# A two-layer hybrid decoder step: the token scale of the mixer's first section taken at PSUM by VectorE, and layer 0's embedding gate fed from normed activations

### What does this kernel compute?

```python
for i in range(DEPTH):                                   # 2 layers, 264 tokens, width 1024
    n = rms_norm(h, norm_mix[i])
    z = n @ w_in[i]                                      # 1024 x 7168
    xa, ya, xb, g_post, g_pre, m_a, m_b = jnp.split(z, SPLIT_IDX, axis=-1)
    ua, ca_new = causal_dwconv(xa, ca0[i], conv_a_w[i])  # 4 taps
    ha, h_last = rg_lru(ua + conv_a_b[i], ...)
    out_a = (ha * jax.nn.gelu(ya)) @ w_a_out[i]
    ub, cb_new = causal_dwconv(g_pre * xb, cb0[i], conv_b_w[i])
    out_b = (g_post * ub) @ w_b_out[i]
    h = h + (jax.nn.sigmoid(m_a) * out_a + jax.nn.sigmoid(m_b) * out_b) @ w_o[i]
    n2 = rms_norm(h, norm_ffn[i])
    h = h + (swiglu(n2, ...) if i % 2 == 0 else moe_swiglu(n2, ...))
    e_i = p[i] @ w_ple_proj[i]
    h = h + jax.nn.sigmoid(rms_norm(h, norm_ple[i]) @ w_ple_gate[i]) * e_i
y = rms_norm(h, final_norm)
```

### What does the change do?

In the mixer's first section VectorE reads PSUM itself, scaled by rstd, and writes xa; ScalarE's evacuation of that section is gone, and the conv of a unit follows the evacuation of the next. In layer 0 the split of unit 3 moves from before the scale to between the scale and the norm. In the GELU the polynomial's multiply-add goes into one VectorE operation and the scale of Tanh. Layer 0's embedding gate becomes a norm-first matrix (ple_mid): its FFN's last add is followed by squares and the statistics matmuls, the projection, a norm into xn, and four units on xn, whose PSUM ScalarE evacuates through Tanh. Layer 1's gate (ple_end) stays early. The second buffer of hx is gone: ga holds it at each early place.

```diff
@@ PE
-            def ple(l, n, done=0):
-                projected(l, range(done, C))
-                early_stats()
-                if l:
-                    pe.wait_ge(sc_done, C)
-                early_matrix(n, HX_PLE[l], before_norm=True)
 ...
-            ple(0, N_PLE[0])
+            norm_stats()
+            projected(0, range(C))
+            matrix(N_PLE[0], xn, xn_ready, 4 * 2, before_norm=True)
@@ ACT, mixer
                 def first_tap(u):
-                    act.wait_ge(xa_scaled, SEC * l + u + 1)
+                    act.wait_ge(evac_done, n0 + u + 1)
 ...
                 for u in range(SEC):
                     if u == l == 0:
-                        evac(n0, xa[:, 0:2, 3:3 + T])
                         small_rows()
                         stats()
                         hi(n0 + LEAD)
+                    elif u < 2:
+                        hi(n0 + u + LEAD)
+                        if u == l == 1:
+                            stats()
+                        if u == 1:
+                            norm_hi()
+                            act.wait_ge(aux_done, AX_VEC)
                     else:
+                        first_tap(u - 2)
                         hi(n0 + u + LEAD)
-                    if u == l == 1:
-                        stats()
-                    if u > 0 or l:
-                        evac(n0 + u, xa[:, 2 * u:2 * u + 2, 3:3 + T])
-                    if u == 1:
-                        norm_hi()
-                        act.wait_ge(aux_done, AX_VEC)
-                    if u:
-                        first_tap(u - 1)
+                first_tap(SEC - 2)
 ...
-                        nc.scalar.activation(gx, gx, ACT.Tanh).then_inc(*tell())
+                        nc.scalar.activation(gx, gx, ACT.Tanh, scale=GELU_A * GELU_C).then_inc(*tell())
@@ ACT, gate of layer 0
+            def ple_mid(n):
+                stats()
+                projected(range(4))
+                norm_hi()
+                projected(range(4, C))
+                for u in range(SEC):
+                    hi(n + u + LEAD)
+                    if u:
+                        early_pair(u - 1, 1, False)
+                    if u == SEC - 1:
+                        early_last(n + u, 1, False, ACT.Tanh, 0.5 * UNSCALE)
+                    else:
+                        evac_ot(n + u, ACT.Tanh, 0.5 * UNSCALE)
@@ DVE, mixer
                 if l == 0:
                     lo(2)
                     lambdas()
-                lo(n0 + LEAD)
-                norm(v("norm_mix", l))
+                    norm(v("norm_mix", l), scaled=lambda: lo(n0 + LEAD))
+                else:
+                    lo(n0 + LEAD)
+                    norm(v("norm_mix", l))
 ...
                 for u in range(SEC):
                     s = slice(2 * u, 2 * u + 2)
-                    evacuated(n + u)
-                    op(V.tensor_tensor(xa[:, s, 3:3 + T], xa[:, s, 3:3 + T], by_rstd(), ALU.mult), xa_scaled)
+                    vec_e.wait_ge(unit_mm, n + u + 1)
+                    bank = 2 * (u % 2)
+                    op(V.scalar_tensor_tensor(out=xa[:, s, 3:3 + T], in0=acc[:, bank:bank + 2, 0:T], scalar=UNSCALE,
+                                              in1=by_rstd(), op0=ALU.mult, op1=ALU.mult), evac_done)
+                    if u:
+                        vec_e.wait_ge(tap_ready, SEC * l + u)
+                        conv(ua, xa, 4, row, bias, u - 1)
                     lo(n + u + 1 + LEAD)
-                    vec_e.wait_ge(tap_ready, SEC * l + u + 1)
-                    conv(ua, xa, 4, row, bias, u)
 ...
-                    op(V.tensor_scalar(gx[:, s, :], gx[:, s, :], 0.044715 * GELU_C, GELU_C, ALU.mult, ALU.add))
-                    settle()
-                    op(V.tensor_tensor(gx[:, s, :], gx[:, s, :], ya[:, s, :], ALU.mult), vec_step if u == SEC - 1 else dv)
+                    op(V.scalar_tensor_tensor(out=gx[:, s, :], in0=gx[:, s, :], scalar=1.0 / GELU_A, in1=ya[:, s, :],
+                                              op0=ALU.add, op1=ALU.mult), vec_step if u == SEC - 1 else dv)
+                    if u == 0:
+                        vec_e.wait_ge(tap_ready, SEC * l + SEC)
+                        conv(ua, xa, 4, row, bias, SEC - 1)
@@ DVE, gate of layer 0
+            def ple_mid(n):
+                norm(v("norm_ple"))
+                vec_e.wait_ge(aux_done, AX_PLE[0])
+                for u in range(SEC):
+                    s = slice(2 * u, 2 * u + 2)
+                    if u < SEC - 1:
+                        lo(n + u + LEAD)
+                    if u:
+                        early_pair(u - 1, 1)
+                    if u == SEC - 1:
+                        last_to_early(n + u, gated_add, 1)
+                        lo(n + u + LEAD)
+                        continue
+                    evacuated(n + u)
+                    op(V.scalar_tensor_tensor(out=ya[:, s, :], in0=ot[:, ots[0] % 2], scalar=1.0, in1=ya[:, s, :],
+                                              op0=ALU.add, op1=ALU.mult), ot_free)
+                    ots[0] += 1
+                    settle()
+                    op(V.scalar_tensor_tensor(out=h[:, s, :], in0=ya[:, s, :], scalar=0.5, in1=h[:, s, :],
+                                              op0=ALU.mult, op1=ALU.add), h_ready)
```

More of the change, by code:

```diff
@@ L59 @@
 GELU_C = math.sqrt(2.0 / math.pi)
+GELU_A = 0.044715
 A_EXT = 3 + T + 24
@@ L112, in program @@
         xn = sb("xn", [P, 2, C, T], F16)
-        g16 = sb("g16", [P, C, 2 * LAYERS + 1])
+        g16 = sb("g16", [P, C, LAYERS + 2])
         ga = sb("ga", [P, 2, C, T], F16)
@@ L170, in program @@
         sq = sa
-        hx = [ga, gb]
+        hx = ga
         ua, gx, gy = w1[:, 0], w1[:, 1], w1[:, 2]
@@ L240, in program @@
         hx_hi, hx_lo = sem("hx_hi"), sem("hx_lo")
-        xa_scaled, tap_ready, g_scaled, t_ready = sem("xa_scaled"), sem("tap_ready"), sem("g_scaled"), sem("t_ready")
+        tap_ready, g_scaled, t_ready = sem("tap_ready"), sem("g_scaled"), sem("t_ready")
         gate_out = sem("gate_out")
@@ L274, in program @@
         AX_VEC = AX_GAIN + 2
+        BY_LAST = 3
         AX_P = AX_VEC + 1 + LAYERS * PC
@@ L288, in program @@
                 AX_POS = AX_MASK + 3 + 1
[L289 to L292, removed]
+                AX_ROUTED = at = AX_POS + BY_LAST
+            AX_NORM.append(at + 1 + C * l)
+            AX_PLE.append(at + 1 - l + C)
+            at += 1 + C
         AX_NORM.append(at + 1)
@@ L391, in load_gu @@
                 elif j == SLOTS + 1:
-                    sp.wait_ge(xn_ready, 4 * 4)
+                    sp.wait_ge(xn_ready, 4 * 5)
                 else:
@@ L593, in early_unit @@
                         hi, lo = th[:, k, m * P:(m + 1) * P], tl[:, k, m * P:(m + 1) * P]
-                        nc.tensor.matmul(acc[:, m, 0:T], hi, x[:, 0, k, :], start=(k == 0), stop=False)
-                        nc.tensor.matmul(acc[:, m, 0:T], lo, x[:, 0, k, :], start=False, stop=False)
+                        nc.tensor.matmul(acc[:, m, 0:T], hi, hx[:, 0, k, :], start=(k == 0), stop=False)
+                        nc.tensor.matmul(acc[:, m, 0:T], lo, hx[:, 0, k, :], start=False, stop=False)
                     if k % 2:
@@ L599, in early_unit @@
                             for m in range(2):
-                                last = nc.tensor.matmul(acc[:, m, 0:T], th[:, j, m * P:(m + 1) * P], x[:, 1, j, :],
+                                last = nc.tensor.matmul(acc[:, m, 0:T], th[:, j, m * P:(m + 1) * P], hx[:, 1, j, :],
                                                         start=False, stop=(j == C - 1))
@@ L607, in early_matrix @@
                 for u in range(1, SEC):
-                    unit(n + u, u, u % 2, hx[turn % 2], C, 256, between=between if u == 1 else None,
+                    unit(n + u, u, u % 2, hx, C, 256, between=between if u == 1 else None,
                          last_unit=before_norm and u == SEC - 1)
@@ L718, in mixer @@
                 n0 = N_MIX[l]
-                early_matrix(n0, HX_MIX[l], early_stats if l else first_stats)
+                early_matrix(n0, 2 * l, early_stats if l else first_stats)
                 if l == 0:
                     embeddings()
-                pe.wait_ge(xn_ready, 4 * (2 * l + 1))
+                pe.wait_ge(xn_ready, 4 * (3 * l + 1))
                 sections(n0 + SEC, 2, xn)
@@ L752, in projected @@
                     last.then_inc(aux_full, 1)
-            def ple(l, n, done=0):
-                projected(l, range(done, C))
-                early_stats()
-                if l:
-                    pe.wait_ge(sc_done, C)
-                early_matrix(n, HX_PLE[l], before_norm=True)
             mixer(0)
-            early_matrix(N_GU, HX_FFN, early_stats)
+            early_matrix(N_GU, 1, early_stats)
             pe.wait_ge(xn_ready, 4 * 2)
@@ L795, in _ @@
             keep_warm(8)
-            pe.wait_ge(nh_ready, 4 * 4)
+            pe.wait_ge(nh_ready, 4 * 5)
             rows_of_tokens(0, 0)
@@ L805, in _ @@
```

(162 more changed lines are left out.)

2 lines of the change are left out of this document (removed).

### What did one profiled run look like?

How to read it: one execution, slowest core, us unless ns; L and a number is a source line. 1 busy time by engine, 2 the same in 40 slices (tenths; PEclk the granted TensorE clock), 3 DMA queues, 4 the chain that set the end, 5 groups by cost and what they waited for, 6 DMA issues and landing times.

```text
span 1174.8 us, 27209 instructions
## 1 busy us (share of the span) xinstructions
PE 1139.4 (97%) x11871; PEld 919.3 (78%) x11871; DVE 872.5 (74%) x975; ACT 651.7 (55%) x681; POOL 26.8 (2%) x60
## 2 busy tenths in 40 slices
PE   7899999999999999889999998999999999999996
PEld 5788888888888888778888885877777777776565
DVE  5996896779766667896988677977676676767455
ACT  5575644466545457576564446855465555555252
POOL 4000001000000001000001000000000000000000
PEclk9999999999999999999999999999999999999998
DMA  9665566555665654356566654999999999998601
GB/s 284 198 226 180 187 209 215 181 186 171 218 211 181 212 183 143 127 187 223 177 227 228 218 214 178 401 408 396 380 392 382 375 386 379 397 388 320 245 1 39
DMA packets 171069, 289.33 MB, mean 246 GB/s; under 512 B 5195, under 2 KB 132187, under 8 KB 170954
## 3 DMA queue, kind: packets, MB, share of 16 engines
q1 hardware_dynamic: 169040, 283.20, 67.7%
q0 software_dynamic: 1728, 4.16, 1.3%
q10 hardware_dynamic: 202, 0.51, 0.2%
HBM read 286.53 MB, written 1.52 MB: 245 GB/s over the span
## 4 chain that ended last, share of the span: by engine, by line
PE 88%; DVE 7%; ACT 3%; issue 1%; DMA 1%; ACTq 0%; SPq 0%; DVEq 0%
PE acc L572 15%; PE acc L574 15%; PE acc L573 15%; PE aux L916 12%; PE acc L902 5%; PE acc L901 5%; PE acc L903 5%; PE aux L937 2%; PE acc L558 1%; PE acc L564 1%; PE acc L557 1%; PE aux L846 1%; DVE wl L1596 1%; PE aux L750 1%; PE aux L729 1%
## 5 line engine op out<-in xcount | busy, mean ns | idle before, releaser
L1596 DVE SCALAR_TENSOR_TENSOR wl<-raw,wh 128x2048 f16<-128x2048 f32 x124 | 283.3, 2288 | 87.0 <-ACT wh L1092 86.6
L572 PE MATMUL acc<-xn,wh 128*128 128x264 f16 x1184 | 326.8, 276 | 7.6 <-ACT xa L1136 5.0
L574 PE MATMUL acc<-xn,wl 128*128 128x264 f16 x1184 | 326.8, 276 | 0.0
L573 PE MATMUL acc<-xn,wh 128*128 128x264 f16 x1184 | 326.8, 276 | 0.0
L1092 ACT ACTIVATE wh<-raw 128x2048 f16<-128x2048 f32 x124 | 235.6, 1902 | 2.2 <-DMA raw<-in_w_in 2.2
L902 PE MATMUL acc<-ga,wh 128*128 128x96 f16 x1536 | 199.4, 206 | 1.3 <-issue 1.3
L901 PE MATMUL acc<-ga,wh 128*128 128x96 f16 x1536 | 199.4, 206 | 0.0
L903 PE MATMUL acc<-ga,wl 128*128 128x96 f16 x1536 | 199.4, 206 | 0.0
L1602 DVE SCALAR_TENSOR_TENSOR wl<-raw,wh 128x2048 f16<-128x2048 f32 x64 | 144.2, 2287 | 59.4 <-ACT wh L1101 59.4
L1101 ACT ACTIVATE wh<-raw 128x2048 f16<-128x2048 f32 x64 | 121.9, 1910 | 100.1 <-PE acc L903 96.3
L902 PEld LDWEIGHTS acc<-ga,wh 128*128 128x128 f16 x1536 | 150.3, 98 | 7.8 <-issue 7.6
(11 more groups left out here) (334 smaller groups left out, 1807.1 us busy)
## 6 DMA issues: line engine op xcount, KB each, us to landing
raw<-in_moe_w_gu SPq DMA_DIRECT2D x64, 1024.0 KB, 10.0
raw<-in_w_in SPq DMA_DIRECT2D x56, 1024.0 KB, 5.1
raw<-in_ffn_w_gu SPq DMA_DIRECT2D x24, 1024.0 KB, 5.3
sa<-in_moe_w_gu SPq DMA_DIRECT2D x16, 1024.0 KB, 9.3
xb<-in_moe_w_gu SPq DMA_DIRECT2D x16, 1024.0 KB, 10.7
raw<-in_ffn_w_dn SPq DMA_DIRECT2D x12, 1024.0 KB, 4.9
ya<-in_moe_w_dn SPq DMA_DIRECT2D x10, 1024.0 KB, 7.5
sg<-in_moe_w_dn SPq DMA_DIRECT2D x10, 1024.0 KB, 7.5
```

Source lines behind the costliest of these rows:

```text
L572: nc.tensor.matmul(bank, hi, x[:, 0, x0 + k, :], start=(k == 0), stop=False)
L573: nc.tensor.matmul(bank, hi, x[:, 1, x0 + k, :], start=False, stop=False)
L574: last = nc.tensor.matmul(bank, lo, x[:, 0, x0 + k, :], start=False, stop=(k == k_chunks - 1))
L1596: op(V.scalar_tensor_tensor(out=wl[:, s, 0:size], in0=raw_slot[s][:, 0:size], scalar=WS, in1=wh[:, s, 0:size], op0=ALU.mult, op1=ALU.subtr ...
```

### What were the times without the change?

| | us |
|---|---|
| time, median of 3 runs | 1177.38 (1176.94 to 1178.35) |
| the profiled execution: time | 1176.44 |
| its span | 1174.8 |
| PE busy | 1139.4 (97%) |
| PEld busy | 919.3 (78%) |
| DVE busy | 872.5 (74%) |
| ACT busy | 651.7 (55%) |
| chain that ended last | PE 88%, DVE 7%, ACT 3%, issue 1%, DMA 1% |
| one weight split on DVE (wl, 124 of that form) | 2.288 each |
| the high half on ACT (wh, 124 of that form) | 1.902 each |

### What was predicted before the run?

TensorE, busy 97% of the span, was taken to set the end. Stalls net of idle time, gate and clock summed to about +14 us, less some overlap +13: 1190.5 us, range 1183 to 1197.

### Did it help?

The kernel now needs 0.90% more time.

The changed kernel takes 1188.61 us (median; 1186.16 to 1190.0) against 1177.73 us before: a ratio of 1.0090, 95% interval 1.0072 to 1.0109, 10.9 us slower. The profiled execution took 1188.07 us, with a span of 1186.4 us. TensorE's share of the span is unchanged.

What follows compares the result with a forecast made beforehand.

Steps and rivals of the forecast that it cites:

- That the place in the queue sets the stall: Both mixers' first section: TensorE stands until VectorE's first use of the scale, behind the whole norm, frees the third unit's banks.
- The size of the stalls: TensorE stands from about 30 to 40.5 us and 489.4 to 498.8 us: about 10.5 and 9.5 us.
- The idle time that would go: TensorE's 4.5 and 3.1 us of idle time in the mixers goes, since VectorE then runs ahead with the splits.
- The clock: Behind the two long new stalls TensorE's granted clock falls too, an estimate of +2 to +3.4 us.
- The mixers in all: Mixers 0 and 1, stalls less the idle time that goes: net about +6.0 and +6.4 us, before the clock.
- Layer 0's gate: Norm in front again, mostly hidden by the projection's matmuls, +1.5 us; tail loses VectorE work, about -1.5 us.
- The tail: End of layer 0's gate: loses VectorE work where TensorE idles 3.3 us, about -1.5 us.
- some overlap: Unsized deduction from the summed terms, about +14 us, giving +13.
- The other side: VectorE's load paces the mixers, so shorter work gives back stall and idle time: 1171 us; faster by over 0.2%: 0.05.

### Why was the prediction right, and where its terms were off?

The main cause: in the changed kernel the evacuation that frees the PSUM banks for a mixer's third unit stands in VectorE's queue behind the whole norm, so TensorE, which sets the end, stalls for 9.4 us in mixer 0 and 8.3 us in mixer 1 and then works at about half its clock for some microseconds. With the mixers' first section alone put back the kernel took 1174.3 us instead of 1188.6; with that section alone changed in the kernel before it took 1191.2 us instead of 1177.6. The prediction was right in this mechanism; several sizes in its sum were not.

- **That the place in the queue sets the stall.** The prediction said that TensorE would stand until the first use of the scale behind the norm. It did. With VectorE's evacuations moved ahead in its queue, and the same instructions otherwise, the kernel took 1170.2 us. In mixer 1 the second unit's last matmul ended at about 495.8 us, and VectorE read its first unit at 503.35 us. The evacuation waited there behind the norm's 8 multiplications and the 4 operations that split their results, on the same engine. The Trainium skill, page "TensorE: Matmul & The Clock Gate", table at its head, says that VectorE's queue is strictly first in, first out; the trace agrees, as the evacuation started at 503.35 us, right behind the last of these, though its unit had been ready since before 495.8 us.
- **The size of the stalls.** Foretold were 10.5 and 9.5 us, measured 9.4 and 8.3 us. In mixer 0 the second unit was put to end at about 30 us; in the kernel before it ended at 31.1 us, and in the changed one at 32.3 us. In mixer 1 VectorE was ready sooner: from the statistics matmuls to its first use of the scale it took 12.2 us, where it had taken 13.7 us.
- **The idle time that would go.** In the kernel before TensorE idled 4.5 and 3.1 us in these stretches, and the prediction let that go because VectorE would run ahead with the weight splits. It went: the trace has no other wait of TensorE there. The reason is another one: those waits had ended with evacuations by ScalarE (5.0 us for xa, 2.6 us for ya), whose queue stood behind taps that waited for VectorE. In mixer 0 ScalarE's first tap started at 41.90 us, right behind VectorE's first multiplication by the scale, and the evacuation for which TensorE waited 2.4 us came only at 44.70 us. In the changed kernel VectorE evacuates xa, and at 41.60 us it started the next split hardly earlier than before (41.72 us).
- **The clock.** Foretold was an estimate of +2 to +3.4 us for the slower clock behind the stalls. That it would fall to about half was right: 0.52 and 0.56 in the windows behind the stalls, 1.00 in these stretches of the kernel before. With idle matmuls, which change no result, put into both stalls the clock stayed at 1.00 and the mixers took 2.4 and 1.6 us less, some 4 us, so the term was somewhat too small. The whole kernel took 5.1 us less, 1183.5 us, but about 1 us of that lies outside the mixers. The Trainium skill, page "TensorE: Matmul & The Clock Gate", section "What's actually happening", has two states, 1.2 and 2.4 GHz; the trace agrees, with matmuls of 264 columns 0.22 us apart behind the stall and 0.11 us apart ahead of it.
- **The mixers in all.** Foretold were +6.0 and +6.4 us without the clock, so 14.4 to 15.8 us with it; measured were +6.6 and +6.4 us with it, 13.0 us. With the clock kept up by idle matmuls the mixers cost 4.1 and 4.8 us more than before: the term for the stalls was 3.5 us too large, of which 2.3 us are their length, and the term for the clock 0.6 to 2 us too small. These errors cancel in part, which is luck.
- **Layer 0's gate.** Foretold was about zero: +1.5 us for the norm in front, -1.5 us at the tail. The front measured +1.7 us (from the FFN's last matmul to the gate's first: 9.25 us instead of 7.56 us). The tail was undersized: the matmuls that had waited 3.3 us there for activations from ScalarE wait no longer, and the whole gate is 2.0 us shorter.
- **The sum.** The terms of the prediction add up to 14.4 to 15.8 us; it took off "some overlap" and forecast +13. No run shows that overlap. The measured +10.9 us is lower because of the stalls and the gate, so the deduction, made for another reason, brought the forecast closer.
- **The other side.** The prediction named 1171 us if VectorE's load paced the mixers. It did not: a kernel with the same VectorE work in a better order took 1170.2 us, so the load did not stand in the way of that time; the order did.

VectorE's read of PSUM is not dear here. Its eight evacuations times the scale took a median of 700 ns in the changed kernel, and the eight multiplications in place from SBUF 708 ns before. The Trainium skill, page "VectorE: DVE Perf Modes", section "The TRN2 errata — SBUF-src ops pay a fixed extra latency per instruction", gives a larger fixed part for a PSUM source than for SBUF (120 against 58 cycles); these two forms don't show it, and here the measurement decides.

What stays open: the 1.71 us ahead of mixer 0's norm and the 1.3 us that the experts' stretch gave back in the profiled execution. From the first expert gather to the statistics of the last gate the kernel before takes 408.2 us, a kernel with only the mixers changed 408.7 us, and the five kernels with layer 0's new gate and the shorter GELU 406.9 to 408.2 us (the changed one 407.0). Part of the 1.3 us may therefore belong to the change, but with one profiled execution of each kernel that is not shown.

### What carries over to other kernels?

When one instruction takes over both an evacuation and a later step, it takes on the later step's place in its engine's queue too: put down when the bank was freed and when it will be, and set the instruction by the bank's deadline, not by the data flow. Here VectorE's evacuation with the scale folded in, with its order of taps and weight split, was worth 4.1 us over ScalarE's evacuation once it stood early (1170.2 against 1174.3 us), and cost 14.3 us when it stood behind the norm (1188.6 us). A stall of the engine that sets the end can cost more than its length when the clock falls behind it: here 17.7 us of waits brought about 4 us more. A busy share does not show this: TensorE's was 97% before and after, while a list of its waits named the one line that cost the time.

### What did the runs show of the hardware that was not expected?

- Idle matmuls put into the two stalls kept TensorE's granted clock at 1.00 behind them (0.52 and 0.56 without), and the mixers took some 4 us less, though the evacuations that TensorE waited for kept their place in VectorE's queue. The waits for VectorE that are left are 2.5 us instead of 17.7 us, as the idle matmuls fill the rest.
- TensorE's granted clock in the first 26 us differs between profiled executions of kernels that are equal up to there: 1.00 from 18 to 26 us with a mixer's first two evacuations moved ahead, 0.79 with all four moved. Between profiled executions the first mixer's start shifted by up to 1.7 us. This may be part of why single executions of one kernel lie some microseconds apart; that is not shown.
